# Second half of the gate projection moved behind the last recurrence, own weights reordered, zero products in four waits

## What was changed

The second half of the gates is projected between the two group norm sums instead of between `recur(5)` and `recur(6)`; it uses another bank of PSUM. The order of the own weights follows, and with it when the sync engine issues each transfer. ScalarE takes the second sigmoid after the group norm's root, with a table load before and after. VectorE multiplies the first branch with its gate before it waits for the last recurrence. Products of zeros (`stay_warm`) stand ahead of four waits behind the group norm.

```diff
@@ -407,6 +407,7 @@
         LAST = {"turn": 6, "grams": 4, "mv": 4, "l2": 5, "l2t": 7, "app0": 6, "l4": 5, "l4t": 7, "app1": 4, "l8t": 6, "app2": 5,
                 "app3": 4, "e": 5, "o": 7}
         STATE_BANK, MISC_BANK = 0, 1
+        LATE_GATE_BANK = 0
         OUT_BANK, BRANCH_BANKS = 2, (3, 1)
         CONV_BANK = 3
         ln_sums = lambda r: psum[:, MISC_BANK, QUARTER + r * TO:QUARTER + (r + 1) * TO]
@@ -579,7 +580,7 @@
 
         ROW_BANKS = {1: (0, 1, 4, 5), 3: (4, 5, 6, 7)}
         POST_BANKS = {1: (3, 2, 6, 7), 3: (4, 5, 6, 7)}
-        own_parts = [("rg", 1), ("conv", 4), ("gates", 8), ("branch", 4), ("out", 4), ("query", 8)]
+        own_parts = [("rg", 1), ("conv", 4), ("gates", 4), ("branch", 2), ("late_gates", 4), ("late_branch", 2), ("out", 4), ("query", 8)]
         O, n = {}, 0
         for name, count in own_parts:
             O[name] = n
@@ -726,10 +727,7 @@
             for o in range(O["conv"], N_OWN):
                 if o in homed:
                     continue
-                if o == O["out"] + 1:
-
-                    sp.wait_ge(carry_sum, 4)
-                if own_before(o) == O["branch"]:
+                if o == O["late_branch"] + 1:
 
                     sp.wait_ge(tm_sum, 8)
                     load_homed(0)
@@ -738,6 +736,7 @@
                     sp.wait_ge(eo_sum[1], 1)
                     sp.dma_start(sub_keys.rearrange("p n k e -> p n (k e)"), w2_sub.rearrange("n p w -> p n w")).then_inc(tail_loaded, 16)
                     sp.dma_start(final_gain, g_row).then_inc(tail_loaded, 16)
+                if o == O["out"] + 1:
 
                     sp.wait_ge(carry_sum, 4)
                     load_homed(2)
@@ -1283,9 +1282,9 @@
             pe.wait_ge(rows_copied, CONV_ROWS)
             turn_rows(conv_rows, CONV_BANK, 0, 4).then_inc(rows_turned, 1)
 
-            def own_gates(half):
-                for g in range(half * KD, (half + 1) * KD):
-                    own_rows("gates", g, MISC_BANK, x_own[:, g % KD, XW - TO:XW])
+            def own_gates(part, chunks):
+                for k in chunks:
+                    own_rows(part, k, MISC_BANK if part == "gates" else LATE_GATE_BANK, x_own[:, k, XW - TO:XW])
 
             def conv_sum(r):
 
@@ -1554,7 +1553,7 @@
             value_product(1, 0)
             recur(1)
             pe.wait_ge(cv_formed, CV_DIFF)
-            own_gates(0)
+            own_gates("gates", range(KD))
             recur(2)
             first_power(1, 0)
             first_turned(1, 0)
@@ -1569,8 +1568,6 @@
             apply_power(1, 1, 1)
             recur(5)
             second_products(1, 0)
-            pe.wait_ge(cv_formed, CV_VARIANCE)
-            own_gates(1)
             recur(6)
             third_product(1, 1)
             apply_power(1, 0, 1)
@@ -1584,7 +1581,6 @@
             apply_power(1, 0, 3)
 
             pe.wait_ge(state_ready, 9)
-            pe.wait_ge(gate_sig, 2)
             for hh in (1, 0):
                 pe.wait_ge(app_ready[hh], 8)
                 pe.wait_ge(gram_ready[hh], 10)
@@ -1626,26 +1622,38 @@
             pe.wait_ge(eo_ready[0], 4)
             recur(NCH - 1).then_inc(out_sum, 1)
 
+            def stay_warm(bank, n):
+
+                for _ in range(n):
+                    pe.matmul(psum[:, bank, 0:P], zeros[:], const("ident"), start=True, stop=True)
+
             def group_sum(src, bank):
                 for m in range(4):
                     mm = pe.matmul(psum[:, bank, m * TO:(m + 1) * TO], const("headones"), src[:, m, :], start=True, stop=True)
                 mm.then_inc(gn_sum, 1)
 
+            own_gates("late_gates", range(0, 2))
             pe.wait_ge(o_ready, 1)
             group_sum(o_all, 4)
+            own_gates("late_gates", range(2, 4))
             pe.wait_ge(gn_formed, GN_SQUARES)
             group_sum(gn_s, 5)
+            own_gates("late_gates", range(4, KD))
+            pe.wait_ge(cv_formed, CV_VARIANCE)
             pe.wait_ge(mid_ready, 1)
-            for k in range(4, KD):
-                own_rows("branch", k, BRANCH_BANKS[1], branch[:, k, :], first=4)
+            for k in range(4):
+                own_rows("late_branch", k, BRANCH_BANKS[1], branch[:, 4 + k, :], last=3)
 
 
             chunk = lambda v, k: v[:, k % 2, k // 2 * TO:(k // 2 + 1) * TO]
+            stay_warm(5, 5)
             pe.wait_ge(merged_ready, 2)
             turn_rows(merged_rows, 6, 0, 2).then_inc(rows_turned, 1)
+            stay_warm(5, 3)
             pe.wait_ge(turns_copied, MERGED_COPIED)
             for k in range(KD):
                 own_rows("out", k, 2, chunk(merged, k))
+            stay_warm(5, 3)
             pe.wait_ge(rows_copied, OUT_ROWS)
             turn_rows(out_rows, 7, 0, 2).then_inc(rows_turned, 1)
             def scores(half):
@@ -2340,6 +2349,9 @@
                     stack_add(c - 3)
                 elif c == 7:
                     stack_add_effects()
+            dve.wait_ge(gate_sig, 1)
+            dve.wait_ge(own_used, O["branch"] + 2)
+            dve.tensor_tensor(part[:, 0, :], gates2[:, 0, :], psum[:, BRANCH_BANKS[0], 0:QUARTER], ALU.mult)
             dve.wait_ge(out_sum, 1)
             for hh in range(2):
                 dve.wait_ge(eo_ready[hh], (4, 2)[hh])
@@ -2362,10 +2374,8 @@
 
 
             dve.wait_ge(gate_sig, 2)
-            for b in range(2):
-                dve.wait_ge(own_used, O["branch"] + 2 * (b + 1))
-                ins = dve.tensor_tensor(part[:, b, :], gates2[:, b, :], psum[:, BRANCH_BANKS[b], 0:QUARTER], ALU.mult)
-            step(ins)
+            dve.wait_ge(own_used, O["late_branch"] + 2)
+            step(dve.tensor_tensor(part[:, 1, :], gates2[:, 1, :], psum[:, BRANCH_BANKS[1], 0:QUARTER], ALU.mult))
             dve.tensor_tensor(merged_rows, part[:, 0, :], part[:, 1, :], ALU.add).then_inc(merged_ready, 2)
             dve.wait_ge(rows_turned, MERGED_TURN)
             dve.tensor_copy(merged.rearrange("p a b -> p (a b)"), psum[:, 6, 0:2 * P]).then_inc(turns_copied, 1)
@@ -2788,9 +2798,9 @@
             act.wait_ge(rows_turned, CONV_TURN)
             act.activation(glu_sig, conv_half(1), ACT.Sigmoid).then_inc(in2_copied, 1)
 
-            def gates_out(half):
-                act.wait_ge(own_used, O["gates"] + 4 * (half + 1))
-                act.activation(gates2[:, half, :], psum[:, MISC_BANK, 0:QUARTER], ACT.Sigmoid).then_inc(gate_sig, 1)
+            def gates_out(half, part, bank):
+                act.wait_ge(own_used, O[part] + 4)
+                act.activation(gates2[:, half, :], psum[:, bank, 0:QUARTER], ACT.Sigmoid).then_inc(gate_sig, 1)
 
             def copy_power(tg, hh, name, k, dst):
                 nt = group(tg)[1]
@@ -2858,13 +2868,12 @@
             act.wait_ge(cv_formed, CV_DIFF)
             act.activation(conv_sq, conv_y, ACT.Square).then_inc(cv_act, 1)
             copy_mv(1, 0)
-            gates_out(0)
+            gates_out(0, "gates", MISC_BANK)
             copy_l2(1, 0)
             copy_second(1, 1)
             act.wait_ge(cv_formed, CV_VARIANCE)
             act.activation(conv_mean, conv_mean, ACT.Sqrt).then_inc(cv_act, 1)
             copy_second(1, 0)
-            gates_out(1)
             copy_power(1, 1, "l8t", 6, G_L8T)
             copy_power(1, 0, "l8t", 6, G_L8T)
             act.wait_ge(cv_formed, CV_SCALED)
@@ -2890,6 +2899,9 @@
             act.activation(gn_s, gn_d, ACT.Square).then_inc(gn_formed, 1)
             act.wait_ge(gn_formed, GN_VARIANCE)
             act.activation(gn_sd, gn_sd, ACT.Sqrt).then_inc(gn_formed, 1)
+            load_table(ACT.Sigmoid)
+            gates_out(1, "late_gates", LATE_GATE_BANK)
+            load_table(ACT.Sqrt)
 
             act.wait_ge(own_used, O["out"] + 4)
             act.activation(out_rows, psum[:, 2, 0:QUARTER], ACT.Copy).then_inc(rows_copied, 1)
@@ -3014,12 +3026,12 @@
 
     def row_pairs(w):
 
-        return w.reshape(KD // PAIR, PAIR, P, D).transpose(0, 2, 1, 3).reshape(KD // PAIR, P, PAIR * D)
+        return w.reshape(-1, PAIR, P, D).transpose(0, 2, 1, 3).reshape(-1, P, PAIR * D)
 
     gates0 = 22 * P
     branches = np.concatenate([g["w_conv_out_2"], g["w_rwkv_out_2"]], 0)
     w2_own = np.concatenate([row_pairs(v) for v in (
-        w[:, 0:D], w[:, gates0:gates0 + D], w[:, gates0 + D:gates0 + 2 * D], branches, g["w_o_2"],
+        w[:, 0:D], w[:, gates0:gates0 + D], branches[0:D // 2], w[:, gates0 + D:gates0 + 2 * D], branches[D // 2:D], g["w_o_2"],
         g["w_q_2"][:, 0:D], g["w_q_2"][:, D:2 * D])], 0)
     w2_sub = g["sub_keys_2"].reshape(2, 8, NE, P).transpose(0, 3, 1, 2).reshape(2, P, TW)
 
```

## The computation

```python
z = rmsnorm(h, g_mix) @ w_in                 # ..., gate_logits is the last 2 * D_MODEL columns
y_a = conformer_conv(...)                    # silu(layer norm(conv)) @ w_conv_out
o = wkv7_scan(...)                           # recurrence over the sequence
mean = jnp.mean(o, axis=-1, keepdims=True)   # group norm per head of 64
var = jnp.mean(jnp.square(o - mean), axis=-1, keepdims=True)
o = ((o - mean) * lax.rsqrt(var + GN_EPS)) * gn_g + gn_b
y_b = ((o + bonus) * g) @ w_rwkv_out
gate_a, gate_b = jnp.split(jax.nn.sigmoid(gate_logits), 2, axis=-1)
h = h + (gate_a * y_a + gate_b * y_b) @ w_o
h = h + peer_ffn(rmsnorm(h, g_ffn))          # queries, top keys, 32 expert rows per token in this layout
```

## Where the time went without the edit

| what | value |
|---|---|
| time, median of 3 | 674.65 us (673.87 to 675.06) |
| the profiled execution's own time | 681.39 us |
| its span on the slowest core (core 2) | 679.8 us |
| mean granted TensorE clock, core 2 | 0.861 |
| PE / DVE / ACT busy share of the span | 82% / 62% / 42% |
| mean DMA rate over the span | 196 GB/s |

### Profiler output for the unedited kernel

The page is one execution under the profiler, slowest core; times in us unless marked ns, Lnnn a source line. Parts: engine busy times, 40 slices in busy tenths (PEclk is TensorE's granted clock), DMA queues, the critical chain, the costliest instruction groups (busy, mean ns, idle before and its releaser), DMA issues.

```text
span 679.8 us, 13564 instructions; the slowest of 8 cores (667.8 to 679.8 us)
## 1 busy us (share of the span) xinstructions
PE 560.0 (82%) x4975; PEld 466.1 (69%) x4975; DVE 421.4 (62%) x798; ACT 286.4 (42%) x532; POOL 67.3 (10%) x50
## 2 busy tenths in 40 slices
PE   7999999999799999999988898999998781233333
PEld 7997988869698999999978775888876341000000
DVE  4668866758876777777776777483363228644443
ACT  5456464637554555555565663532331011210001
POOL 0000000000100000000000000740100004244520
PEclk8999999999799999999998899999867566555555
DMA  7696623542767877666661236915539915999994
GB/s 211 193 296 202 206 75 125 159 151 64 153 215 218 242 243 212 194 188 189 186 191 48 85 134 201 320 39 178 197 97 302 326 31 150 321 341 330 340 338 167
DMA packets 30400, 133.49 MB, mean 196 GB/s; under 512 B 3312, under 2 KB 5872, under 8 KB 22656
## 3 DMA queue, kind: packets, MB, share of 16 engines
q1 hardware_dynamic: 24656, 98.09, 46.7%
q0 software_dynamic: 5680, 34.54, 15.7%
HBM read 132.49 MB, written 0.13 MB: 195 GB/s over the span
## 4 chain that ended last, share of the span: by engine, by line
PE 61%; DMA 15%; DVE 13%; issue 6%; ACT 3%; DVEq 0%; POOL 0%; SPq 0%; ACTq 0%; POOLq 0%
PE psum L835 16%; DMA big<-expert_uv,big 11%; PE psum L893 9%; PE psum L877 7%; PE psum L1345 6%; PE psum L1192 4%; PE psum L1139 3%; DMA ring<-w_ffn 2%; DVE w_lo L615 2%; PE psum L1428 2%; PE psum L849 1%; DMA big<-w_own 1%; PE psum L925 1%; DMA ring<-w_in 1%; PE psum L859 1%
## 5 line engine op out<-in xcount | busy, mean ns | idle before, releaser
L615 DVE TENSOR_TENSOR w_lo<-ring,w_hi 128x1024 fp32r<-128x1024 f32 x107 | 130.7, 1221 | 59.4 <-ACT w_hi L601 59.0
L601 ACT ACTIVATE w_hi<-ring 128x1024 fp32r<-128x1024 f32 x107 | 112.7, 1057 | 66.8 <-DVE big L2034 26.5
L835 PE MATMUL psum<-x_hi,w_hi 128*128 128x256 f32 (+1 forms) x368 | 105.2, 286 | 6.5 <-DVE w_lo L615 4.3
L835 PE MATMUL psum<-x_lo,w_hi 128*128 128x256 f32 (+1 forms) x368 | 104.6, 284 | 0.0
L835 PE MATMUL psum<-x_hi,w_lo 128*128 128x256 f32 (+1 forms) x368 | 104.5, 284 | 0.0
L1698 PE MATMUL psum<-big 128*32 128x256 f32 x256 | 34.0, 625 | 76.5 <-DVE big L2451 76.5
L1698 PEld LDWEIGHTS psum<-big 128*32 128x32 f32 x256 | 7.5, 140 | 102.4 <-issue 102.3
L835 PEld LDWEIGHTS psum<-x_hi,w_hi 128*128 128x128 f32 x368 | 70.2, 191 | 9.2 <-issue 8.2
L835 PEld LDWEIGHTS psum<-x_lo,w_hi 128*128 128x128 f32 x368 | 70.0, 190 | 0.8
L835 PEld LDWEIGHTS psum<-x_hi,w_lo 128*128 128x128 f32 x368 | 70.2, 191 | 0.0
L2459 DVE SCALAR_TENSOR_TENSOR big<-big 128x1024 f32<-128x1024 f32 x32 | 39.2, 1228 | 47.8 <-DMA big<-expert_uv,big 47.4
(11 more groups left out here) (376 smaller groups left out, 1029.7 us busy)
## 6 DMA issues: line engine op xcount, KB each, us to landing
ring<-w_ffn SPq DMA_DIRECT2D x66, 512.0 KB, 4.3
ring<-w_in SPq DMA_DIRECT2D x33, 512.0 KB, 4.4
own_late<-w_own SPq DMA_DIRECT2D x14, 1024.0 KB, 10.0
big<-w_own SPq DMA_DIRECT2D x13, 1024.0 KB, 7.8
big<-w_cmp SPq DMA_DIRECT2D x8, 512.0 KB, 8.0
ring<-w_out SPq DMA_DIRECT2D x8, 512.0 KB, 3.6
big<-w_rg SPq DMA_DIRECT2D x8, 320.0 KB, 5.6
hx<-x_t SPq DMA_DIRECT2D x2, 512.0 KB, 6.9
```

Of the source, the lines that this page charges most:

```text
L601: act.activation(w_hi[:, n % RING, :], ring[:, n % RING, :], ACT.Copy).then_inc(high_ready, 1)
L615: eng.tensor_tensor(w_lo[:, n % RING, :], ring[:, n % RING, :], w_hi[:, n % RING, :].bitcast(F32), ALU.subtract).then_inc(low_ready2 if n ...
L835: mm = pe.matmul(dst, w[:, slot, k * P:(k + 1) * P], x[:, k, t0:t0 + width], start=(n == 0), stop=(n == 3 * len(chunks) - 1))
```

## Timing with the edit

The edit cost 0.76% of the run time.

| | kernel before | changed kernel |
|---|---|---|
| time, median of 20 runs | 675.34 us | 681.0 us |
| ratio, 95% interval | | 1.0076 (1.0051 to 1.0101) |
| profiled execution's own time, span of its slowest core | 681.39, 679.8 us | 679.8, 678.2 us |
| cores' spans in that execution, median of 8 | 671.0 us | 673.2 us |

What follows compares the result with a forecast made beforehand. One chain was taken to bind: TensorE's products, then short VectorE and ScalarE steps, up to the first experts. Terms -3.9 +2.0 -6.4 +1.3 = -7.0 us gave 667.6 us, between 663.5 and 672.5 us.

Steps and rivals of the forecast that it cites:

- 3.9 us off: Up to the first experts: moving the gates' second half out of TensorE's never-idle 4.34 us stretch saves 3.9 us.
- 2 us added: Behind the recurrence, in the group norm's waits: the late gates, at a clock still 0.50, add 2 us.
- 6.4 us off: From about the second branch on: filled waits let the clock rise to 0.81; branch, output, transposes and queries save 6.4 us.
- 1.3 us of stall: Output projection: twelve transfers queue from about 509 us, the last output weights land near 535 us; TensorE stalls 1.3 us.
- The strongest way to slower: Clock stays 0.50; late gates 4.5 us, zeros 1 us, output's wait 2.5 us, against 3.9 us gained: 678.8 us; slower 0.07.

## Review

### Why the prediction was wrong

The main cause of the slower time is that the output projection waits for its weights, 5.0 us on average over the cores, and its last products then run at half clock. Two things come together. The late gates keep four of the seven weight slots until the group norm, so the output's last three transfers (1 MB each) are issued one by one as those products end, where three of the output's four had been issued ahead of the query transfers before. And two query transfers that could have moved earlier now stand ahead of them in the queue. From the merge to the output rows the kernel takes 12.4 us instead of 8.6 us. With these two query transfers issued ahead, into a stretch of about 13 us in which nothing was issued, and nothing else altered, it takes 6.3 us, and the whole kernel takes 0.9999 (0.9978 to 1.0020) of the time before, where the changed kernel takes 1.0076 and, on the same chip and without the zeros in the last four waits, 1.0069 (1.0039 to 1.0100). With the two query transfers out of the way the output's last three are issued at the same times as in the changed kernel (within 0.2 us on core 0) and land 5 to 6 us earlier. So the slots alone don't cost the time; what stands ahead in the queue does. A kernel with late gates and slots to spare was not run. Even with the weights on time the kernel is only level with the one before, where 7 us less was forecast; the two halts told below, 5.4 us together, are of that size, but taking the first of them away did not bring it.

Point by point:

- *3.9 us off by taking the gates' second half out of the stretch where TensorE is never idle.* Right: that stretch shrank by 3.6 us on the median of the cores.
- *2 us added by the late gates in the group norm, since the clock would still be low.* Too pessimistic. The clock was 1.00 already, a quarter of the gates took 1.00 us, and the group norm with the gates in it took 6.2 us against 7.6 without them. The rows behind this came from core 2, which had at most 0.81 from 470 us on, as had core 3; the other six of the same execution had 1.00 in most of that time up to the last recurrences, and 0.50 from there.
- *6.4 us off through a clock that rises.* The mechanism was right. With products of zeros alone, in the waits of the old kernel, the clock stays at 1.00 where it was 0.50 (2.4 GHz instead of 1.2), and the kernel takes 0.9967 (0.9948 to 0.9986) of the time before, 2.2 us less. In the change the gain reached only the group norm and the merge (1.4 and 1.7 us); in the output the clock fell back to 0.50 during the wait for weights. The Trainium skill ("TensorE: Matmul & The Clock Gate", "What's actually happening") says that the throttled clock is the default and that activity lifts it; the trace agrees on both sides: 0.50 before the waits were filled, 1.00 after, and 0.50 again in the changed kernel's waits for weights, on core 7 after a stretch of 5 us with 2.9 us of products in it.
- *1.3 us of stall: the output's last weights land near 535 us, and TensorE wants them about then.* This is the step that failed, the term that was mis-sized. TensorE stood 5.0 us for these weights, and with the clock that fell meanwhile the stretch from the merge to the output rows was 6.1 us longer than with the two query transfers out of the way (12.4 against 6.3). The landing was forecast about right, by two errors that cancel: 536.1 us on the median of the cores. On core 0 the queue of twelve transfers began at 504.8 us, not 509, and its eighth, the output's last, landed 31 us later, not 26, because the order of issue left the DMA share at 0.60 and 0.64 up to 515 us. What was wrong is when TensorE wants them: it began the output's products at 527.4 us on the median, and without waits it would have wanted the last pair some 3 us later (an estimate from 1.0 us per pair), about 5 us before they landed. The timetable had been read from core 2, which in the profile before began the output at 537.5 us where the median core began at 532.7. Four more query transfers follow the output's last one within 7 us, but they do so in the faster kernel too, at the same times. The Trainium skill ("DMA: Bandwidth & Descriptors", "Queues, rings and completion order") says that one DMA is split over up to 16 rings, that on each engine descriptors are taken in ring order, and that a later one may finish before an earlier one. In this case's traces, 440 to 570 us, every transfer of the sync engine lands in the order of its issue; in the changed kernel the full queue moves at 280 to 340 GB/s in all and takes 8 to 15 us over each transfer up to the output's last. With that order kept, what is ahead of a transfer delays it.
- *Nothing was counted for halts of TensorE.* The stretch up to the sum of the recurrence's outputs, with the small products that carry the state on (the carry products) in it, grew by 3.9 us, against nothing forecast. 3.3 us of it on average is a halt: TensorE stands, and the profile shows nothing that it waits for, where there was at most 1.05 us before. It stands there because the new order issues the sub keys, 1.1 MB, at that moment: with them moved behind the output's weights, the halt was at most 0.8 us on five cores and at most 1.4 us on the others. The Trainium skill ("Runtime: NRT & Kernel Launch", "Instruction fetch mechanics") says that instructions are streamed in blocks of 16 KiB through a DMA queue and that this is mostly hidden; the profile's queue q8, marked "instruction", does move blocks of about 16 KB (41 packets, 0.67 MB), and here it is not hidden: on all eight cores the halt ends 1.3 to 1.5 us after such a block has landed. So the halt is, as far as times show it, a wait for instructions. That the block comes late because the bulk transfer is ahead of it is inferred; what was shown is that the halt shrinks when the transfer goes elsewhere. Taking this halt away made no difference that the runs resolve (1.0015 against 1.0024 of the time before, with 0.4% to either side of each); in the profiled executions of these two the stretch with the carry products was 2.9 us shorter without the halt, and the stretch from the first gather to the end 1.2 us longer. Why the end does not follow is not shown.
- A second halt, 2.1 us on average among the query products, is part of the 2.0 us by which that stretch grew. It too ends 1.3 to 1.6 us after an instruction block on every core, while query weights fill the DMA. Without the zeros it was absent, and with products of zeros put into the kernel before it was at most 1.2 us, above 0.8 on two cores. Why the zeros bring it about is open.
- *The strongest way to slower: the clock stays at 0.50, the late gates cost 4.5 us, the zeros 1 us and the output's last weights 2.5 us, against 3.9 us gained.* That put the time at 678.8 us, but by a clock that stays low. The clock did rise; that the time came near (681.0 us) is luck. It came by the last part of that sentence, the wait for the output's last weights, there given 2.5 us and measured at 5.0, and by the halts, which are not in it.

Open also: why the stretch with the carry products stays at 31.6 us against 29.8 when its halt is gone (on core 0 of that kernel the clock was 0.66 to 0.68 from 490 to 505 us, and 1.00 before the change), and 1.3 us between the first gather and the end, a stretch that varied from 109.6 to 113.8 us over kernels whose code is the same there.

### What to carry to other kernels

When a product is moved later, ask what it holds until then: a weight slot is not free for the next transfer, and in a queue with one fixed order everything behind that transfer waits too. Write down the issue time of each transfer behind the move and what stands ahead of it, and let transfers to free places pass a transfer that must wait for a slot. Size the wait on both sides, when the weights land and when the engine wants them, and read both from several cores. Filling short waits of TensorE to keep its clock gained 2.2 us where the weights were on time, and nothing measurable where the next stage waited for DMA anyway.

### What the runs showed that was not expected

- A bulk transfer of 1.1 MB beside a run of many small products stopped TensorE for 1.1 to 4.7 us without any releaser in the profile; with no transfer there the stop was 1.4 us at most. All 97 stops of TensorE above 0.8 us that have no releaser, between 470 and 556 us of eight traces, end 1.0 to 1.6 us after a 16 KB packet on the instruction queue has landed: that is how to know one in a profile.
- Products of zeros that nobody reads, 29 in the group norm's waits and 16 in the four behind, took the granted clock from 0.50 to 1.00 over 15 us and about 2.2 us off the kernel (0.9967 of 672.7 us).
- Cores of one execution differ: in the profiled execution of before, cores 2 and 3 had a mean clock of 0.86 and a last recurrence 3 to 8 us later than the other cores. A term sized from one core alone can be off by that.
